# Cached-page attention in a decoder step: logits of the next step made ahead in a second set of PSUM banks, with the loop written out

## The chip, the cores and the metric

One core of a Trainium2 chip runs the whole program. Its engines are TensorE (PE: matrix products and transposes, which write only to the PSUM banks), VectorE (DVE), ScalarE (ACT), GpSimd (POOL) and SyncE (SP). Each runs its own instructions in order and waits for the others by semaphores. SyncE and GpSimd also issue the loads here; sixteen DMA engines move the bytes. The metric is the time of one execution in microseconds on the device; lower is better.

## The reference

The program is one inference step of a decoder of two layers for a prompt of 256 tokens and, beside it, eight sample sequences with 8 new tokens and 1024 cached ones each. Both groups share all weights. The first layer's mixer runs "stick-breaking" attention heads and linear-attention heads side by side. The change lies in the stick-breaking attention of the eight sample sequences, which reads cached K and V rows through a page table (8 pages of 128 rows for each sequence, 8 heads of 64):

```
def sb_mixer(q, k, v, q_base):
    ...
        z = jnp.einsum('bqhd,bkhd->bhqk', qi, k).astype(jnp.float32) * (dh ** -0.5)
        before = k_pos[None, :] < q_pos[:, None]
        log_keep = jnp.where(before, jax.nn.log_sigmoid(-z), 0.0)
        after = lax.cumsum(log_keep, axis=3, reverse=True) - log_keep
        w = jnp.where(before, jnp.exp(jax.nn.log_sigmoid(z) + after), 0.0)
        return jnp.einsum('bhqk,bkhd->bqhd', w.astype(v.dtype), v)
```

So for each query: logits against all keys, a softplus of each, a running sum of these from the last key backwards, an exponential, and the weighted sum of the values.

## The kernel before, in words

The stages of the program run one after the other, each as a block in which every engine has its own list; a block ends when all engines are through. The stage of the change is `stick_sample`. It stands between the prompt's attention (`stick_prompt`) and the linear attention. It treats two sequences at a time in `STEPS` = 4 steps, as a loop of four rounds on every engine (`Fori`).

A step needs 16 pages of K and 16 of V. A page is 128 partitions by 512 float32, 256 KB, and is loaded by a DMA of its own, whose number is read from the page table by the issuing engine (`load_pages`). SyncE loads the first of the two sequences, GpSimd the second. There is one buffer for K and one for V for each of the two (`K[s]`, `VV[s]`), so a group of pages can be loaded only when the last step's has been read: K waits for the logits of the step before (`logit_ready`), V for its products with V (`out_ready`). Both queues issue in order: V of step 0; then for each later step K, V and 8 rows of the new tokens' values (`new_values`). K of step 0 is issued by the stage before.

The chain of a step is this. ScalarE copies the queries into a block layout `QB` and the new keys into `KN`. TensorE makes the logits into PSUM banks 0 to 2 (L1298, and L1302 for the new keys). VectorE copies their positive part (L1372). ScalarE makes the softplus of the absolute value in three passes (L1348 to L1350). VectorE masks, runs the backward sum (L1377), subtracts (L1379) and adds the fill (L1381). ScalarE takes the exponential (L1352). TensorE transposes the weights into banks 3 to 5 (L1310, L1313). ScalarE and VectorE copy them out into `pT` (L1354, L1357, L1384). TensorE multiplies them with V into bank 6 (L1323), once all V pages of the step have landed. VectorE copies the result (L1387), TensorE transposes it in bank 7 (L1328), and VectorE puts it in its place (L1397). There is one buffer `soft` (two planes of 1032 columns) for the chain.

Of the kernel before, what the change touches and what calls it, by code (L numbers as in the profile page):

```python
# [33 lines left out]
PAST = 1024  # L34
PAGE = 128
NPG = PAST // PAGE
# [37 lines left out]
SCALE = 64 ** -0.5  # L74
# [32 lines left out]
def build(nc, io):  # L107
    ctx = ExitStack()
    with ctx:
# [6 lines left out]
        PS = ctx.enter_context(nc.psum_tensor("PS", [P, 8, 512], F32))  # L116
# [1101 lines left out]
        def stick_sample(QT, KTT, V, OT, K, pages):  # L1218
# [7 lines left out]
            with ExitStack() as stage:  # L1226
                def tile(name, shape):
# [12 lines left out]
                KN = OT[:, 4:8, :].rearrange("p k n -> p (k n)")[:, (NPG + 1) * P:(NPG + 1) * P + 8 * LS]\  # L1240
                    .rearrange("p (a k) -> p a k", a=4)
# [10 lines left out]
                def loads_of(eng, s, keys_in, values_in):  # L1252

                    def new_values(g):
                        b = 2 * g + s
                        at = slice(LS * b, LS * b + LS) if isinstance(b, int) else bass.ds(b * LS, LS)
                        eng.dma_start(VN[s], io["new_rows"][0, at, :]).then_inc(values_in.sem, 16)
                    eng.wait_ge(stored.sem, stored.at(0))
                    load_pages(eng, pages, 0, s, VV, io["sb_v"], values_in)
                    new_values(0)  # L1260
                    with eng.Fori(1, STEPS) as g:
                        load_pages(eng, pages, g, s, K, io["sb_kT"], keys_in, (logit_ready.sem, logit_ready.at(0) + g))
                        load_pages(eng, pages, g, s, VV, io["sb_v"], values_in, (out_ready.sem, out_ready.at(0) + g))
                        new_values(g)
# [5 lines left out]
                @block.gpsimd  # L1270
                def _(pool):
                    step = Chain(pool, pool_step)
                    step(pool.memset(QB, 0.0))

                    step(pool.memset(of_query, 0.0))
                    step(pool.affine_select(out=of_query, in_=of_query, compare_op=ALU.not_equal, fill=1.0, base=0,
                                            pattern=[[0, P // LS], [1, LS]], channel_multiplier=-1))
                    step(pool.memset(earlier, 1.0))
                    step(pool.affine_select(out=earlier, in_=earlier, compare_op=ALU.is_gt, fill=0.0, base=0,
                                            pattern=[[-1, LS]], channel_multiplier=1))  # L1280
                    assert step.n == BUILT
                    pool_step.count = step.n

                    loads_of(pool, 1, value_in[0], value_in[1])

                @block.tensor
                def _(pe):
                    pe.wait_ge(pool_step.sem, pool_step.at(BUILT))
                    nc.tensor.matmul(PS[:, 7, 0:LS], of_query, earlier, start=True, stop=True).then_inc(summed.sem, 1)
                    with pe.Fori(0, STEPS) as g:  # L1290

                        for s in (page_in[0], value_in[0]):
                            pe.wait_ge(s.sem, s.at(LOADED) + g * LOADED)
                        pe.wait_ge(seq_ready.sem, seq_ready.at(1) + g)
                        for c in range(2):
                            for s in range(2):
                                for a in range(4):
                                    nc.tensor.matmul(PS[32 * a:32 * a + 32, c, :], QB[:, s, a, :],  # L1298
                                                     K[s][:, 4 * c:4 * c + 4, a, :], start=(s == 0), stop=(s == 1))
                        for s in range(2):  # L1300
                            for a in range(4):
                                mm = nc.tensor.matmul(PS[32 * a:32 * a + 32, 2, 0:LS], QB[:, s, a, :],  # L1302
                                                      KN[:, a, LS * s:LS * s + LS],
                                                      start=(s == 0), stop=(s == 1))
                        mm.then_inc(logit_ready.sem, 1)

                        pe.wait_ge(weight_ready.sem, weight_ready.at(1) + g)
                        for n in range(2):
                            for p in range(4 * n, 4 * n + 4):
                                mm = nc.tensor.transpose(PS[:, 3 + n, (p % 4) * P:(p % 4 + 1) * P],  # L1310
                                                         soft[:, 1, p * P:(p + 1) * P], ident[:])
                            mm.then_inc(turned.sem, 1)
                        nc.tensor.transpose(PS[0:LS, 5, 0:P], soft[:, 1, PAST:W], ident[:]).then_inc(turned.sem, 1)  # L1313
                        for s in (page_in[1], value_in[1]):
                            pe.wait_ge(s.sem, s.at(LOADED_V) + g * LOADED_V)
                        pe.wait_ge(turned_read.sem, turned_read.at(2) + 2 * g)
                        pe.wait_ge(scaled.sem, scaled.at(2) + 2 * g)
                        for s in range(2):
                            for p in range(NPG + 1):
                                for a in range(4):  # L1320
                                    w = pT[:, p, 32 * a:32 * a + 32] if p < NPG else pT[0:LS, p, 32 * a:32 * a + 32]
                                    v = VV[s][:, p, a * P:(a + 1) * P] if p < NPG else VN[s][:, a * P:(a + 1) * P]
                                    mm = nc.tensor.matmul(PS[32 * a:32 * a + 32, 6, s * P:(s + 1) * P], w, v,  # L1323
                                                          start=(p == 0), stop=(p == NPG))
                        mm.then_inc(out_ready.sem, 1)
                        pe.wait_ge(keep_ready.sem, keep_ready.at(1) + g)
                        for s in range(2):
                            mm = nc.tensor.transpose(PS[:, 7, s * P:(s + 1) * P], out_rows[:, s, :], ident[:])  # L1328
                        mm.then_inc(tail_ready.sem, 1)

                @block.scalar
                def _(act):
                    step = Chain(act, act_step)
                    act.wait_ge(pool_step.sem, pool_step.at(BUILT))
                    with act.Fori(0, STEPS) as g:
                        step.loop(g, 2)
                        act.wait_ge(logit_ready.sem, logit_ready.at(0) + g)
                        nc.scalar.activation(KN, KTT[:, :, bass.ds(g * 2 * LS + NPR, 2 * LS)], ACT.Copy)
                        for s in range(2):
                            for hh in range(2):  # L1340
# [3 lines left out]
                                                            QT[rows, :, bass.ds(g * 2 * LS + (NPR + LS * s), LS)],  # L1344
                                                            ACT.Copy)
                        last.then_inc(seq_ready.sem, 1)
                        act.wait_ge(scaled.sem, scaled.at(1) + 2 * g)
                        step(nc.scalar.activation(soft[:, 0, :], z, ACT.Abs, scale=SCALE))  # L1348
                        step(nc.scalar.activation(soft[:, 0, :], soft[:, 0, :], ACT.Exp, scale=-1.0))
                        nc.scalar.activation(soft[:, 0, :], soft[:, 0, :], ACT.Ln, bias=1.0).then_inc(logged.sem, 1)  # L1350
                        act.wait_ge(exponent.sem, exponent.at(1) + g)
                        nc.scalar.activation(soft[:, 1, :], soft[:, 1, :], ACT.Exp).then_inc(weight_ready.sem, 1)  # L1352
                        act.wait_ge(turned.sem, turned.at(1) + 3 * g)
                        nc.scalar.activation(pT[:, 0:4, :].rearrange("p k r -> p (k r)"), PS[:, 3, :], ACT.Copy)\  # L1354
                            .then_inc(turned_read.sem, 1)
                        act.wait_ge(turned.sem, turned.at(3) + 3 * g)
                        nc.scalar.activation(pT[0:LS, NPG, :], PS[0:LS, 5, 0:P], ACT.Copy)\  # L1357
                            .then_inc(turned_read.sem, 1)
                        step.done(STEPS)
# [3 lines left out]
                def _(dve):  # L1363
# [5 lines left out]
                    with dve.Fori(0, STEPS) as g:  # L1369
                        step.loop(g, 3)  # L1370
                        dve.wait_ge(logit_ready.sem, logit_ready.at(1) + g)
                        nc.vector.tensor_scalar(soft[:, 1, :], z, SCALE, 0.0, ALU.mult, ALU.max)\  # L1372
                            .then_inc(scaled.sem, 1)
                        dve.wait_ge(logged.sem, logged.at(1) + g)
# [4 lines left out]
                        step(nc.vector.scalar_tensor_tensor(out=soft[:, 1, :], in0=z, scalar=SCALE,  # L1379
# [3 lines left out]
                        dve.wait_ge(turned.sem, turned.at(2) + 3 * g)  # L1383
                        nc.vector.tensor_copy(pT[:, 4:8, :].rearrange("p k r -> p (k r)"), PS[:, 4, :])\  # L1384
                            .then_inc(scaled.sem, 1)
                        dve.wait_ge(out_ready.sem, out_ready.at(1) + g)
                        nc.vector.tensor_copy(out_rows[:].rearrange("p s n -> p (s n)"), PS[:, 6, 0:2 * P])\  # L1387
                            .then_inc(keep_ready.sem, 1)
                        dve.wait_ge(tail_ready.sem, tail_ready.at(1) + g)
                        for hh in range(2):  # L1390

                            rows = slice(64 * hh, 64 * hh + 64)
                            src = PS[rows, 7, 8 * hh:8 * hh + 1]
                            src = bass.AP(src.tensor, src.offset,
                                          [list(src.ap[0]), [32, 4], [P + 16, 2], [1, LS]])
                            to = OT[rows, 0:4, bass.ds(g * 2 * LS + NPR, 2 * LS)].rearrange("p a (s q) -> p a s q", s=2)
                            nc.vector.tensor_copy(to, src).then_inc(out_read.sem, 1)  # L1397
                        step.done(STEPS)
# [1577 lines left out]
```

## Time and profile before

| | |
|---|---|
| median of 3 runs | 1906.47 us (1903.58 to 1908.2) |
| the profiled execution, its time | 1910.89 us |
| its span, first to last instruction | 1909.3 us |
| TensorE busy, mean granted clock | 1697.0 us (89%), 0.932 |
| VectorE, ScalarE, GpSimd busy | 765.9, 621.1, 118.0 us |
| DMA | 353.09 MB, mean 185 GB/s |
| the stage of the change, in the span | 436.5 to 536.6 us |

The span is the time between the first and the last instruction of the profiled execution; times of rows are counted from its start. TensorE's granted clock is 1.0 at 2.4 GHz and 0.5 at 1.2 GHz. Busy shares are means over the whole program; the stage is read from the rows of its own stretch.

### The profile page before, as it was taken

The numbers are of one execution on the slowest core, as the hardware profiler recorded it, in microseconds if no ns is written. First come the engines' busy times: TensorE is split into PE (matmuls) and PEld (weight loads), VectorE is DVE, ScalarE is ACT, GpSimd is POOL, SyncE is SP. The second block draws the span as 40 slices with busy tenths as digits, with TensorE's granted clock in tenths as the row PEclk, the third lists the DMA queues.
The fourth block names the chain that finished last, engine by engine and source line by source line (L and its number), as shares of the span: only waits on it lengthen the run. The fifth ranks groups of instructions, "written<-read, shape, count | busy, mean of one in ns | idle before, by whom it ended". The sixth has DMA issues, their size and how long they took to land. (4 is left out here: it accounts for less than half of the span.)

```text
span 1909.3 us, 33464 instructions
## 1 busy us (share of the span) xinstructions
PE 1697.0 (89%) x13640; PEld 1480.0 (78%) x13640; DVE 765.9 (40%) x1027; ACT 621.1 (33%) x920; POOL 118.0 (6%) x242
## 2 busy tenths in 40 slices
PE   5999999974569999999999999779977576999999
PEld 3999999952356899999999999754454244699999
DVE  2444445243234444435444453200047454344433
ACT  3333334332211333424333334401046233143332
POOL 0000000013300000000000000103200222000000
PEclk9999999997767999999999999969979787999999
DMA  9596436368933554344753456425342464354430
GB/s 385 212 283 252 172 138 263 135 253 306 348 117 114 223 199 152 137 172 185 301 221 146 164 185 237 172 86 149 115 150 101 148 205 147 147 207 155 155 133 28
DMA packets 72414, 353.09 MB, mean 185 GB/s; under 512 B 11567, under 2 KB 36927, under 8 KB 56416
## 3 DMA queue, kind: packets, MB, share of 16 engines
q1 hardware_dynamic: 60880, 316.91, 44.5%
q0 software_dynamic: 11264, 33.76, 5.6%
q8 instruction: 96, 1.57, 0.3%
q10 hardware_dynamic: 144, 0.59, 0.1%
q14 instruction: 30, 0.25, 0.0%
HBM read 344.60 MB, written 18.03 MB: 190 GB/s over the span
## 5 line engine op out<-in xcount | busy, mean ns | idle before, releaser
L453 DVE TENSOR_TENSOR sb_Wlow<-sb_ring,sb_Whigh 128x2048 fp32r<-128x2048 f32 x158 | 362.0, 2292 | 411.3 <-ACT sb_Whigh L450 411.3
L450 ACT ACTIVATE sb_Whigh<-sb_ring 128x2048 fp32r<-128x2048 f32 x158 | 301.6, 1910 | 307.9 <-PE PS L541 183.5
L541 PE MATMUL PS<-sb_Hhigh,sb_Whigh 128*128 128x320 f32 x1344 | 226.0, 310 | 0.7 <-DVE sb_Wlow L453 0.7
L541 PE MATMUL PS<-sb_Hlow,sb_Whigh 128*128 128x320 f32 x1344 | 224.4, 309 | 0.0
L541 PE MATMUL PS<-sb_Hhigh,sb_Wlow 128*128 128x320 f32 x1344 | 224.4, 309 | 0.0
L541 PEld LDWEIGHTS PS<-sb_Hhigh,sb_Whigh 128*128 128x128 f32 x1344 | 203.6, 188 | 3.1 <-issue 2.2
L541 PEld LDWEIGHTS PS<-sb_Hlow,sb_Whigh 128*128 128x128 f32 x1344 | 204.1, 188 | 0.0
L541 PEld LDWEIGHTS PS<-sb_Hhigh,sb_Wlow 128*128 128x128 f32 x1344 | 204.1, 188 | 0.0
L645 ACT ACTIVATE sb_H<-PS 128x320 f32<-128x320 f32 x88 | 38.5, 438 | 408.3 <-PE PS L541 396.1
L688 DVE TENSOR_TENSOR sb_H<-sb_H,PS 128x320 f32<-128x320 f32 x88 | 42.9, 488 | 243.2 <-ACT sb_H L645 243.2
L541 PE MATMUL PS<-sb_Ghigh,sb_Whigh 128*128 128x320 f32 x704 | 119.1, 309 | 0.0
L541 PE MATMUL PS<-sb_Ghigh,sb_Wlow 128*128 128x320 f32 x704 | 118.9, 309 | 0.0
L541 PE MATMUL PS<-sb_Glow,sb_Whigh 128*128 128x320 f32 x704 | 118.8, 309 | 0.0
L2027 PE MATMUL PS<-sb_C,sb_w 128*128 128x512 f32 x256 | 113.8, 604 | 0.5 <-DVE sb_VC L2120 0.5
L541 PEld LDWEIGHTS PS<-sb_Glow,sb_Whigh 128*128 128x128 f32 x704 | 107.2, 188 | 0.0
L541 PEld LDWEIGHTS PS<-sb_Ghigh,sb_Wlow 128*128 128x128 f32 x704 | 107.2, 188 | 0.0
L541 PEld LDWEIGHTS PS<-sb_Ghigh,sb_Whigh 128*128 128x128 f32 x704 | 107.1, 188 | 0.0
L2027 PEld LDWEIGHTS PS<-sb_C,sb_w 128*128 128x128 f32 x256 | 48.9, 193 | 60.7 <-issue 59.7
L749 PE MATMUL PS<-sb_OT,sb_ring 128*128 128x320 f32 x256 | 73.9, 453 | 4.2 <-PEq L1418 3.3
L316 PE MATMUL PS<-sb_ring,sb_silu_c 128*32 128x128 f32 x2304 | 72.4, 281 | 0.3 <-ACT sb_ada_rows L325 0.3
L316 PEld LDWEIGHTS PS<-sb_ring,sb_silu_c 128*32 128x32 f32 x2304 | 63.5, 113 | 10.5 <-issue 9.1
L749 PEld LDWEIGHTS PS<-sb_OT,sb_ring 128*128 128x128 f32 x256 | 50.9, 200 | 26.5 <-issue 7.8
(416 smaller groups left out, 1870.5 us busy)
## 6 DMA issues: line engine op xcount, KB each, us to landing
sb_ring<-w_slots SPq DMA_DIRECT2D x119, 2048.0 KB, 8.4
sb_s_K<-sb_kT SPq DMA_DIRECT2D x32, 256.0 KB, 5.9
sb_s_K<-sb_kT POOLq DMA_DIRECT2D x32, 256.0 KB, 5.7
sb_s_V<-sb_v SPq DMA_DIRECT2D x32, 256.0 KB
sb_s_V<-sb_v POOLq DMA_DIRECT2D x32, 256.0 KB, 5.5
sb_KS<-slc_kT SPq DMA_DIRECT2D x64, 128.0 KB, 2.6
sb_C<-cmp_k POOLq DMA_DIRECT2D x32, 128.0 KB, 2.7
sb_C<-cmp_k SPq DMA_DIRECT2D x32, 128.0 KB, 2.6
```

Of the source, the lines that this page charges most:

```text
L316: mm = nc.tensor.matmul(PS[32 * m:32 * m + 32, ADA_BANK[a][0], ada_place(a)], silu_c32[:, k, :], ring[:, r, k, m * P:(m + 1) * P], start=( ...
L450: nc.scalar.activation(Ws[0][:, b], columns, ACT.Copy).then_inc(high_done.sem, 1)
L453: nc.vector.tensor_tensor(Ws[1][:, b], columns, Ws[0][:, b], ALU.subtract).then_inc(low_done.sem, 1)
L541: mm = nc.tensor.matmul(to, Ws[w][:, b, q % KT, i, :], ins[x][:, q, :], start=(first and (w, x) == PASSES[0] and q == tiles[0]), stop=(las ...
L645: nc.scalar.activation(S[:, p % 2, :], PS[:, 2 * (p % 2), 0:NT], ACT.Silu)\
L688: nc.vector.tensor_tensor(S[:, p % 2, :], S[:, p % 2, :], PS[:, 2 * (p % 2) + 1, 0:NT], ALU.mult)\
L749: mm = nc.tensor.matmul(PS[:, 4 * half + m, 0:NT], ring[:, r, k, m * P:(m + 1) * P], OT[:, k, :], start=(k == 0), stop=(k == KT - 1))
L2027: mm = nc.tensor.matmul(PS[:, 2 * i + m, :], w1[:, i, m, a, :], C[i][:, :, :, a, :], start=(a == 0), stop=(a == 7))
```

## The change

The loop over the four steps is written out on every engine, and the order of the pieces is changed. Two sets of PSUM banks take turns by the step's number: 0 to 2 and 3 to 5; the transposes of the weights go to banks 6 and 7 always. The products with V and the last transposes go to the first two banks of the step's own set, whose logits have been read. `QB` and `KN` are doubled (the second `QB` lies in the buffer `gated_rows`, the second `KN` behind the first). `soft`, `pT` and the page buffers stay single.

- The loading queues issue V0, K1, then K2 V1, K3 V2, V3 (the number is the step), with the waits as they were.
- TensorE runs logits 0, values 0, logits 1, then logits 2, values 1, logits 3, values 2, values 3. "Values" stands for the transposes, the products with V and the last transposes of a step.
- ScalarE makes the queries of steps 0 and 1 first, then for each step the softplus, the queries of the step after next, and the exponential with its copies.
- VectorE runs for each step the exponents and the copy of the transposes, the positive part of the next step's logits (from step 1 on ahead of this step's last copies), and the last copies.

The diff, cut to its core:

```diff
-                QB = free[:, 2 * W:2 * W + 256].rearrange("p (s a r) -> p s a r", s=2, a=4)
+                QBs = [q.rearrange("p (s a r) -> p s a r", s=2, a=4) for q in
+                       (free[:, 2 * W:2 * W + 256], gated_rows[:].rearrange("p i m n -> p (i m n)"))]
...
-                BUILT = 5
-                z = PS[:, 0:3, :].rearrange("p a n -> p (a n)")[:, 0:W]
+                BUILT = 6
+
+                def z(g):
+                    b = 3 * (g % 2)
+                    return PS[:, b:b + 3, :].rearrange("p a n -> p (a n)")[:, 0:W]
...
+                    def keys(g):
+                        load_pages(eng, pages, g, s, K, io["sb_kT"], keys_in, (logit_ready.sem, logit_ready.at(g)))
+
+                    def values(g):
+                        load_pages(eng, pages, g, s, VV, io["sb_v"], values_in, (out_ready.sem, out_ready.at(g)) if g else None)
+                        new_values(g)
                     eng.wait_ge(stored.sem, stored.at(0))
-                    load_pages(eng, pages, 0, s, VV, io["sb_v"], values_in)
-                    new_values(0)
-                    with eng.Fori(1, STEPS) as g:
-                        load_pages(eng, pages, g, s, K, io["sb_kT"], keys_in, (logit_ready.sem, logit_ready.at(0) + g))
-                        load_pages(eng, pages, g, s, VV, io["sb_v"], values_in, (out_ready.sem, out_ready.at(0) + g))
-                        new_values(g)
+                    values(0)
+                    keys(1)
+                    for g in range(1, STEPS):
+                        if g + 1 < STEPS:
+                            keys(g + 1)
+                        values(g)
...
                 # GpSimd
-                step(pool.memset(QB, 0.0))
+                    for q in QBs:
+                        step(pool.memset(q, 0.0))
...
                 # TensorE
+                    def logits(g):
+                        QB, KN, b = QBs[g % 2], KNs[g % 2], 3 * (g % 2)
                         for s in (page_in[0], value_in[0]):
                             pe.wait_ge(s.sem, s.at(LOADED) + g * LOADED)
-                        pe.wait_ge(seq_ready.sem, seq_ready.at(1) + g)
+                        pe.wait_ge(seq_ready.sem, seq_ready.at(g + 1))
+                        if g >= 2:
+                            pe.wait_ge(out_read.sem, out_read.at(2 * g - 2))
...
+                    logits(0)
+                    values(0)
+                    logits(1)
+                    for g in range(1, STEPS):
+                        if g + 1 < STEPS:
+                            logits(g + 1)
+                        values(g)
...
                 # ScalarE
+                    queries(0)
+                    queries(1)
+                    for g in range(STEPS):
+                        softplus(g)
+                        if g + 2 < STEPS:
+                            queries(g + 2)
+                        weights(g)
...
                 # VectorE
+                    scores(0)
+                    for g in range(STEPS):
+                        exponents(g)
+                        turns(g)
+                        if g and g + 1 < STEPS:
+                            scores(g + 1)
+                        outs(g)
+                        if g == 0:
+                            scores(1)
```

What the functions hold, in the order of the chain: `queries` the copies into `QB` and `KN`, with a wait for the logits of step g-2 (`logit_ready`) from step 2 on; `scores` the positive part, with a wait for the transposes of the step before (`turned`); `softplus` the three passes; `exponents` mask, sum, subtraction and fill; `weights` the exponential and ScalarE's two copies into `pT`, the first with a wait for the step before's products (`out_ready`); `turns` VectorE's copy into `pT`, with the same wait; `outs` the copies of the result.

## Rows read from the trace of the kernel before

**Rows 1.** Windows: length, busy PE, PEld, DVE, ACT, POOL; PEclk; DMA share; GB/s.
```profile
core 0: us, PE busy (x) PEld busy (x) DVE busy (x) ACT busy (x) POOL busy (x), PEclk, DMA share, GB/s
436.50:461.50 25.00, 12.97 (x154) 7.47 (x158) 6.15 (x8) 7.19 (x16) 9.84 (x20) 0.66 0.94 335
...
464.00:489.00 25.00, 12.77 (x205) 8.14 (x203) 7.12 (x11) 6.13 (x11) 9.85 (x19) 0.73 0.98 345
489.00:511.50 22.50, 11.73 (x201) 7.73 (x201) 6.03 (x7) 6.14 (x11) 8.32 (x16) 0.77 1.01 364
...
525.50:536.60 11.10, 8.53 (x155) 6.66 (x155) 1.53 (x4) 1.65 (x3) 0.00 (x0) 0.71 0.01 4
```

**Rows 2.** Timeline of SyncE's issues: start us, us, engine, line, operation, tiles, count.
```profile
446.28 9.02 SPq L1032 DMA_DIRECT2D sb_s_K<-sb_kT  x8
463.43 8.04 SPq L1032 DMA_DIRECT2D sb_s_V<-sb_v  x8
...
473.52 8.78 SPq L1032 DMA_DIRECT2D sb_s_K<-sb_kT  x8
...
511.42 8.04 SPq L1032 DMA_DIRECT2D sb_s_V<-sb_v  x8
```

**Rows 3.** GpSimd's issues: V0, V1, K2 (ns min/median/max, first to last); new rows.
```profile
L1032 POOL DMA_DIRECT2D sb_s_V<-sb_v x8: 537/537/554, 438.6 to 446.6; - x8
...
L1032 POOL DMA_DIRECT2D sb_s_V<-sb_v x8: 537/537/539, 463.9 to 471.8; - x8
...
L1032 POOL DMA_DIRECT2D sb_s_K<-sb_kT x8: 537/537/560, 474.2 to 482.8; - x8
...
472.44 0.52 POOL L1257 DMA_DIRECT2D sb_V<-new_rows  x1
...
520.43 0.52 POOL L1257 DMA_DIRECT2D sb_V<-new_rows  x1
```

**Rows 4.** Issue to landing, GpSimd's K2 pages, then all loads of new rows.
```profile
DMA to landing us min/median/max: 5.6/5.7/5.8
...
DMA to landing us min/median/max: 5.5/6.0/6.2
```

**Rows 5.** Timeline, single operations of the chain; in brackets the idle time before.
```profile
438.79 5.81 PE L1298 MATMUL PS<-sb_s_K,sb_H 128*32 128x512 f32 x32 [0.79 <-ACT sb_H L1343]
...
457.30 0.93 ACT L1343 ACTIVATE sb_H<-sb_QT 64x32 f32 x4
...
463.29 0.42 DVE L1387 COPY sb_s_out<-PS 128x256 f32<-128x256 f32 x1 [6.13 <-PE PS L1323]
...
464.48 3.64 PE L1298 MATMUL PS<-sb_s_K,sb_H 128*32 128x512 f32 x32 [0.27 <-issue]
...
468.32 1.23 DVE L1372 TENSOR_SCALAR sb_H<-PS 128x1032 f32<-128x1032 f32 x1 [3.45 <-PE PS L1302]
...
489.17 3.64 PE L1298 MATMUL PS<-sb_s_K,sb_H 128*32 128x512 f32 x32 [1.26 <-DMA sb_s_K<-sb_kT]
...
525.22 1.06 ACT L1352 ACTIVATE sb_H<-sb_H 128x1032 f32<-128x1032 f32 x1 [4.05 <-DVE sb_H L1381]
...
529.09 3.32 PE L1323 MATMUL PS<-sb_s_V,sb_OT 128*32 128x128 f32 x64 [0.57 <-DVE sb_OT L1384]
...
532.70 1.96 PE L1323 MATMUL PS<-sb_s_V,sb_OT 128*32 128x128 f32 x64
...
535.07 0.42 DVE L1387 COPY sb_s_out<-PS 128x256 f32<-128x256 f32 x1 [6.03 <-PE PS L1323]
...
536.15 0.47 DVE L1397 COPY sb_OT<-PS 64x64 f32 x2 [0.66 <-PE PS L1328]
```

**Rows 6.** Timeline, GpSimd's memset at the stage's start.
```profile
435.83 0.31 POOL L1273 MEMSET sb_H<- 128x256 f32 x1 [20.45 <-POOLq L1040]
```

**Rows 7.** Windows of 2 us: weight loads, then the fastest of page loads.
```profile
430.00:432.00 2.00, 0.53 (x3) 0.21 (x2) 1.40 (x2) 0.00 (x0) 0.00 (x0) 1.00 1.06 451
...
472.00:474.00 2.00, 0.00 (x0) 0.00 (x0) 1.13 (x2) 0.80 (x1) 0.90 (x2) 0.50 1.06 408
```

More of the change, by code:

```diff
@@ L1333, in _, with queries @@
                     step = Chain(act, act_step)
[L1334 to L1338, printed above, removed]
+                    def queries(g):
+                        QB, KN, at = QBs[g % 2], KNs[g % 2], 2 * LS * g + NPR
+                        if g >= 2:
+                            act.wait_ge(logit_ready.sem, logit_ready.at(g - 1))
+                        nc.scalar.activation(KN, KTT[:, :, at:at + 2 * LS], ACT.Copy)
                         for s in range(2):
@@ L1343, in _ @@
                                 last = nc.scalar.activation(QB[rows, s, :, c:c + LS],
-                                                            QT[rows, :, bass.ds(g * 2 * LS + (NPR + LS * s), LS)],
-                                                            ACT.Copy)
+                                                            QT[rows, :, at + LS * s:at + LS * s + LS], ACT.Copy)
                         last.then_inc(seq_ready.sem, 1)
-                        act.wait_ge(scaled.sem, scaled.at(1) + 2 * g)
@@ L1348, in _, with softplus, weights @@
-                        step(nc.scalar.activation(soft[:, 0, :], z, ACT.Abs, scale=SCALE))
+                    def softplus(g):
+                        act.wait_ge(scaled.sem, scaled.at(2 * g + 1))
+                        step(nc.scalar.activation(soft[:, 0, :], z(g), ACT.Abs, scale=SCALE))
                         step(nc.scalar.activation(soft[:, 0, :], soft[:, 0, :], ACT.Exp, scale=-1.0))
                         nc.scalar.activation(soft[:, 0, :], soft[:, 0, :], ACT.Ln, bias=1.0).then_inc(logged.sem, 1)
-                        act.wait_ge(exponent.sem, exponent.at(1) + g)
+                    def weights(g):
+                        b = 3 * (g % 2)
+                        act.wait_ge(exponent.sem, exponent.at(g + 1))
@@ L1355, in _ @@
                             .then_inc(turned_read.sem, 1)
-                        act.wait_ge(turned.sem, turned.at(3) + 3 * g)
-                        nc.scalar.activation(pT[0:LS, NPG, :], PS[0:LS, 5, 0:P], ACT.Copy)\
+                        act.wait_ge(turned.sem, turned.at(3 * g + 3))
+                        nc.scalar.activation(pT[0:LS, NPG, :], PS[0:LS, b + 2, 0:P], ACT.Copy)\
                             .then_inc(turned_read.sem, 1)
-                        step.done(STEPS)
+                    act.wait_ge(pool_step.sem, pool_step.at(BUILT))
@@ L1368, in _, with scores, exponents @@
                     step(nc.vector.tensor_scalar(fill[:], mask[:], -1.0, -NEG, ALU.add, ALU.mult))
[L1369 to L1372, printed above, removed]
+                    def scores(g):
+                        dve.wait_ge(logit_ready.sem, logit_ready.at(g + 1))
+                        if g:
+                            dve.wait_ge(turned.sem, turned.at(3 * g))
+                        nc.vector.tensor_scalar(soft[:, 1, :], z(g), SCALE, 0.0, ALU.mult, ALU.max)\
                             .then_inc(scaled.sem, 1)
-                        dve.wait_ge(logged.sem, logged.at(1) + g)
+                    def exponents(g):
+                        dve.wait_ge(logged.sem, logged.at(g + 1))
                         step(nc.vector.tensor_tensor(soft[:, :, PAST:W], soft[:, :, PAST:W], rep(mask[:], 1, 2),
@@ L1378, in _ @@
                                                           backwards(soft[:, 1, :]), 0.0, ALU.add, ALU.add))
-                        step(nc.vector.scalar_tensor_tensor(out=soft[:, 1, :], in0=z, scalar=SCALE,
+                        step(nc.vector.scalar_tensor_tensor(out=soft[:, 1, :], in0=z(g), scalar=SCALE,
                                                             in1=soft[:, 0, :], op0=ALU.mult, op1=ALU.subtract))
@@ L1382, in _, with turns @@
                             .then_inc(exponent.sem, 1)
-                        dve.wait_ge(turned.sem, turned.at(2) + 3 * g)
-                        nc.vector.tensor_copy(pT[:, 4:8, :].rearrange("p k r -> p (k r)"), PS[:, 4, :])\
+                    def turns(g):
+                        dve.wait_ge(turned.sem, turned.at(3 * g + 2))
+                        if g:
+                            dve.wait_ge(out_ready.sem, out_ready.at(g))
+                        nc.vector.tensor_copy(pT[:, 4:8, :].rearrange("p k r -> p (k r)"), PS[:, 7, :])\
@@ L1385, in _, with outs @@
                             .then_inc(scaled.sem, 1)
-                        dve.wait_ge(out_ready.sem, out_ready.at(1) + g)
-                        nc.vector.tensor_copy(out_rows[:].rearrange("p s n -> p (s n)"), PS[:, 6, 0:2 * P])\
+                    def outs(g):
+                        b = 3 * (g % 2)
+                        dve.wait_ge(out_ready.sem, out_ready.at(g + 1))
+                        nc.vector.tensor_copy(out_rows[:].rearrange("p s n -> p (s n)"), PS[:, b, 0:2 * P])\
                             .then_inc(keep_ready.sem, 1)
-                        dve.wait_ge(tail_ready.sem, tail_ready.at(1) + g)
+                        dve.wait_ge(tail_ready.sem, tail_ready.at(g + 1))
+                        at = 2 * LS * g + NPR
```

38 lines of the change are left out of this document (20 added, 18 removed).

## The prediction

> **What bounds the kernel now.** I read the windows view first, cut where the page loads of this stage start and stop, then SyncE's order of issues, then GpSimd's, then the chain of the single operations. The stage runs from 436.5 to 536.6 us of the span. In its middle, from 464.0 to 511.5 us, the DMA share is 0.98 to 1.01 while TensorE works for about half the time: two steps of K and V pages there are paid by the loads [rows 1]. One group (K or V of a step, 16 pages of 256 KB) is 4.19 MB. In the last 11.1 us no page moves any more: only products and copies are left. The loads are issued in the order V0 K1 V1 K2 V2 K3 V3, alternately into the two buffers [rows 2], so while one buffer waits to be read, the other fills. GpSimd's half is the later one: eight issues of V1 start there from 463.9 to 471.8, those of K2 from 474.2 to 482.8, with 1.2 us from the end of the small load of new rows (472.44 + 0.52) to the next group [rows 3]. A page lands 5.7 us after the end of its issue, the new rows 6.0 us after [rows 4]. Checked on K2: 482.8 + 0.54 + 5.7 = 489.0, and the logits that wait for it start at 489.17, by a wait on that DMA [rows 5].
>
> **The change, step by step.** The computation of a step is the same, operation for operation. What moves is the order on every engine, and on the two loading queues that order becomes V0 K1 K2 V1 K3 V2 V3. There are still only one K buffer and one V buffer for each of the two sequences. On the two queues K2 stands directly behind K1 and needs the logits of step 1 done; V3 stands directly behind V2 and needs the products of step 2 done. At both places nothing else is queued that could use the DMA engines. I follow the path with the rows' durations, on the clock of the profiled execution; "values" are the products with V.
>
> (a) One more memset of 128x256 ahead of GpSimd's count, in front of the first product: the one there takes 0.31 us [rows 6], and each is waited for. Its bounds are 0 and 0.4; I take 0.4.
>
> (b) Step 0 stays as it is. Logits of step 1 end at 468.32 now (start of the copy behind them), so at 468.7. In the kernel before, V1 had started loading at 463.43 [rows 2]; now SyncE and GpSimd both stand at K2 until 468.7 with V1 behind it.
>
> (c) K2 on GpSimd: 0.6 us after release (463.29 to 463.9), eighth issue 8.6 us later at 477.9, landed at 477.9 + 0.54 + 5.7 = 484.1 [rows 3 to 5].
>
> (d) Logits of step 2, which now precede the values of step 1 on TensorE, wait for that. TensorE has idled some 15 us, and the trace has such a start: the first logits, granted 0.5 (1.2 GHz), took 5.81 us, against 3.64 us behind other work [rows 5]. With the small products behind them 6.0, hence 490.2. If it is quicker by 2.2 us nothing is won, because V1 decides next.
>
> (e) V1: behind K2 at 478.4 + 1.2 = 479.6; eighth issue at 487.5, new rows issued 0.6 later, landed at 488.1 + 0.52 + 6.0 = 494.6. Values of step 1: 529.09 to 535.07 is 6.0 us [rows 5], so 500.6.
>
> (f) K3: the queue reaches it at 488.6 + 1.2 = 489.8, logits of step 2 release it at 490.2 + 0.6 = 490.8; eighth issue at 499.4, its end at 500.0.
>
> (g) V2: reached at 501.2, released at 500.6 + 0.6 = 501.2; new rows issued 8.55 us later, landed 6.5 us after that: 516.3. Logits and transposes of steps 3 and 2 lie beside this load: K3 lands at 505.6, 6.0 and about 3 us later they are through.
>
> (h) Values of step 2: 522.3. Only then may V3 be loaded: from release to landed it is 520.43 + 0.52 + 6.0, less 511.42 (SyncE's first issue) and the 0.14 us that SyncE needs behind a release (463.29 to 463.43): 15.7 us [rows 2 to 5], so 538.0. In the kernel before this wait cost little, because K3 was still on its way when V3 was released.
>
> (i) The softplus chain of step 3 hides here: vector work 4.05 us [rows 5] behind the copies of step 2 at 523.9, then exponential, transposes and copies, ready near 532. So 6 us of overlap are won and not used: the values wait for V3. They end at 544.0, and the copies behind them (535.07 to 536.62) make 545.6.
>
> The stage ended at 536.6, so the sum is +9.0 us: about 5 from V1's place behind K2, about 4 more from V3's load standing alone, less the part of step 3's chain that no longer stands at the end. No row after this stage shows a wait that could take it up; the next block starts when all engines are through.
>
> Costs that the trace does not show. The rate of the four groups K2 to V2: my count gives 47.0 us for 16.8 MB; the best long stretch, 364 GB/s [rows 1], gives 46.1, and 335 GB/s, the mean of V0 and K1, gives 50.1. So -1 to +3 us, and I keep the count, which is nearest to the stretch with both queues full. The clock: values wholly at 2.4 GHz save some 1.3 us twice (the first 64 products take 3.32 us, begun at the lower level, the 64 of the second sequence 1.96), wholly at 1.2 GHz they cost as much: -2.6 to +2.6, and I take the mixed 6.0 that all steps show. Loops written out: the back edge costs TensorE 0.27 us of issue [rows 5], at most 1 us over three edges and mostly under the loads; fixed page places could shorten GpSimd's issues, but V0, which has them already, starts eight in 8.0 us (438.6 to 446.6), V1 in its loop in 7.9 [rows 3]. Longer code could cost; that is a rival. The copies for the queries of step g+2 (four of the five take 0.93 us) move to a place between the softplus and an exponential that waits 4.05 us for VectorE, and so are hidden [rows 5]; without that cover they would cost some 1 us a step. The added waits for banks and for pT name work that is done steps earlier; behind them stand copies of the same engine that need the same step's products anyway, so I cost them at nothing, and at one semaphore's 0.1 to 0.2 us each if not.
>
> **Rivals.** First, the loads go faster when K2, V1, K3 and V2 stand in one unbroken row. Weight loads reach 451 GB/s here, page loads 408 in their best 2 us [rows 7]. At 451 a group takes 9.3 us; with 2 us allowed for the way behind a start from nothing, K2 lands at 480.6 (469.3 + 9.3 + 2), logits of step 2 end at 486.6, V1 lands at 489.9, K3 at 499.2, V2 at 508.5; values of step 2 end at 514.5, V3 lands at 526.4 (0.6 + 9.3 + 2), and the stage ends at 534.0. That is -2.6 us, 1903.9 us by the median: not slower. It decides from 9.8 us a group, 427 GB/s held over all five. Against it stand the best long stretch of page loads (364) and GpSimd's own issues, which need 8.6 to 9.1 us a group and 1.2 between two. The Trainium skill (DMA: Bandwidth & Descriptors, Specifications) names 435 GB/s as the fabric's ceiling; by it a group would take an estimated 9.6 us and this rival would end near -1 us. The page loads of this trace have not come up to it. Second, the code: four copies of the loop bodies on five engines must be brought in while the DMA engines are full. If a stall lasts as long as a page's way, 5.7 us, two or three of them on the loading queues or TensorE add 11 to 17 us: +20 to +26, about 1929 us. Against it: the prompt's attention just before runs written-out code beside the loads of K0 without stalls. Third, the chain of operations is what bounds the steps: the logits leave the chain of steps 1 to 3 and the stage gets shorter by three times 3.64 plus the small products, 11.5 us, 1895 us. The DMA share of rows 1 speaks against it, and so does V3's load, which cannot start before step 2 is through.
>
> **How the numbers follow.** The profiled execution took 1910.89 us with a span of 1909.3; with the sum it would be 1919.9. The median of the runs is 1906.47, lower than this execution, and I add the 9.0 to it: 1915.5. A difference of 0.2%, 3.8 us, is about what a measurement tells from none, so slower starts at 1910.3 and faster ends at 1902.7. Chances: the forecast 0.70, in 1911 to 1921 by the bounds above (-1 -2.6 -1 below; +3 +2.6 above); fast loads 0.12; code 0.10; the chain as bound 0.05; the rest, spread, 0.03. Fast loads mostly end within 0.2%, code is slower: slower 0.81, same 0.13, faster 0.06. To leave out no more than 0.2, the range takes in a part of fast loads and of code: 1908 to 1922.
>
> **What would show it.** In the changed kernel: SyncE's and GpSimd's first K2 issue right behind the logits of step 1 and some 5 us of nearly idle DMA before it; logits of step 2 starting on a wait for K pages about 15 us later; values of step 1 waiting for V; a second idle stretch of the DMA of some 6 us between V2 and V3; values of step 3 starting on a wait for V, with the softplus of step 3 long done; the next block 9 us later. It is wrong if V2 lands before 510 us, if V3 is not the last wait, or if engines idle where neither a load nor another engine releases them.

## The result, and the profile after

The changed kernel is slower: 1920.25 us median (1914.81 to 1933.18, 8 runs) against 1908.79 us (1903.58 to 1912.29, 8 runs), a ratio of 1.0067 with a 95% interval of [1.0037, 1.0097]. In a second series it took 1923.32 us (9 runs) against 1908.8 (18 runs), ratio 1.0078 [1.0050, 1.0106]. The forecast was 1915.5 in 1908 to 1922; the first median lies in that range, the second above it.

In every kernel below "the stage" runs from SyncE's first issue in it to SyncE's first load of the next block.

| | before | after | second trace of before | second trace of after |
|---|---|---|---|---|
| span of the profiled execution, us | 1909.3 | 1921.2 | 1909.5 | 1921.6 |
| mean granted clock of TensorE | 0.932 | 0.926 | 0.932 | 0.922 |
| start of the stage | 436.55 | 438.72 | 436.29 | 435.22 |
| length of the stage | 100.43 | 108.87 | 100.27 | 110.64 |
| from its end to the end of the span | 1372.3 | 1373.6 | 1372.9 | 1375.7 |

So of the 11.9 us between the first two spans, 8.4 lie in the stage (predicted: 9.0), 2.2 ahead of it and 1.3 behind it, where the code is the same.

The page of after first: its span, TensorE's row, and the queue that brings in code (packets, MB, share of the DMA engines).

```profile
span 1921.2 us, 33274 instructions
...
PE 1699.1 (88%) x13640; PEld 1479.1 (77%) x13640; DVE 765.4 (40%) x1027; ACT 620.9 (32%) x920; POOL 117.5 (6%) x243
...
q8 instruction: 101, 1.65, 0.3%
```

The work is the same, and the written-out code is 5 packets more (101 against 96). Next, SyncE's issues in after, which answer to [rows 2].

```profile
438.72 8.06 SPq L1032 DMA_DIRECT2D sb_s_V<-sb_v  x8
...
448.16 30.07 SPq L1032 DMA_DIRECT2D sb_s_K<-sb_kT  x16
479.00 8.07 SPq L1032 DMA_DIRECT2D sb_s_V<-sb_v  x8
...
490.88 8.45 SPq L1032 DMA_DIRECT2D sb_s_K<-sb_kT  x8
502.24 8.02 SPq L1032 DMA_DIRECT2D sb_s_V<-sb_v  x8
...
524.88 8.41 SPq L1032 DMA_DIRECT2D sb_s_V<-sb_v  x8
```

The second row is K1 and K2 in one: sixteen issues need some 17 us, and the row lasts 30, for the queue stands between them. V1, which SyncE issued at 463.43 before, comes at 479.00. The timeline of the engines shows the places where the path waits; the last bracket is the idle time of that engine and its releaser. These lines answer to [rows 5].

```profile
470.66 0.54 POOL L1032 DMA_DIRECT2D sb_s_K<-sb_kT  x1 [11.48 <-PE PS L1317]
...
485.23 5.30 PE L1313 MATMUL PS<-sb_s_K,sb_H 128*32 128x512 f32 x32 [15.27 <-DMA sb_s_K<-sb_kT]
...
496.23 3.21 PE L1340 MATMUL PS<-sb_s_V,sb_OT 128*32 128x128 f32 x64 [4.46 <-DMA sb_V<-new_rows]
...
508.27 5.72 PE L1313 MATMUL PS<-sb_s_K,sb_gated_rows 128*32 128x512 f32 x32 [5.25 <-DMA sb_s_K<-sb_kT]
...
518.57 2.96 PE L1340 MATMUL PS<-sb_s_V,sb_OT 128*32 128x128 f32 x64 [3.34 <-DMA sb_V<-new_rows]
...
525.35 0.56 POOL L1032 DMA_DIRECT2D sb_s_V<-sb_v  x1 [13.65 <-PE PS L1340]
...
533.34 0.69 DVE L1430 COPY sb_OT<-PS 128x512 f32<-128x512 f32 x1 [3.16 <-PE PS L1327]
...
539.41 3.64 PE L1340 MATMUL PS<-sb_s_V,sb_OT 128*32 128x128 f32 x64 [5.89 <-DMA sb_V<-new_rows]
```

TensorE now waits for DMA in every step from step 1 on, and once for 15 us. The weights of step 3 are ready with the copy at 533.34 + 0.69, and its products wait 5.4 us more for V3. Windows of 2 us show when the DMA engines have nothing to do (columns as in [rows 1]; the last two are the DMA share and GB/s).

```profile
466.00:468.00 2.00, 1.79 (x20) 0.59 (x24) 0.18 (x1) 0.00 (x0) 0.00 (x0) 1.00 0.03 8
...
470.00:472.00 2.00, 0.00 (x0) 0.00 (x0) 1.23 (x1) 0.68 (x1) 0.74 (x2) 1.00 0.34 97
472.00:474.00 2.00, 0.00 (x0) 0.00 (x0) 0.00 (x0) 1.94 (x3) 0.88 (x2) 1.00 0.81 277
...
484.00:486.00 2.00, 0.78 (x4) 0.20 (x8) 0.00 (x0) 0.00 (x0) 1.08 (x2) 0.50 1.03 384
...
516.00:518.00 2.00, 0.00 (x0) 0.00 (x0) 0.99 (x1) 0.98 (x1) 0.00 (x0) 1.00 0.41 131
518.00:520.00 2.00, 1.43 (x40) 1.43 (x44) 0.00 (x0) 1.94 (x3) 0.00 (x0) 0.84 0.00 1
...
526.00:528.00 2.00, 0.00 (x0) 0.00 (x0) 1.93 (x3) 0.00 (x0) 0.93 (x2) 1.00 0.87 265
```

There are two idle stretches, 464 to 470.5 and 517 to 525.5, and between them an unbroken row, which from 480 on runs at about 385 GB/s.

### The profile page after: what moved, and what is told of

The parts are those of the page before. It is cut to its first block and busy times, and to the rows that moved or that the text cites. A ratio compares the mean times of both kernels' runs of the same rounds, so it can differ in the third digit from the quotient of the medians.

```text
span 1921.2 us, 33274 instructions
## 1 busy us (share of the span) xinstructions
PE 1699.1 (88%) x13640; PEld 1479.1 (77%) x13640; DVE 765.4 (40%) x1027; ACT 620.9 (32%) x920; POOL 117.5 (6%) x243
```

## The experiments

My theory was that of the forecast: the order of the loads makes the two idle stretches, and they are the loss. The rivals were the old order of the loads with the new order on TensorE, the written-out code, and the place of the chain of operations. Three kernels take these apart, two more take away one wait each, two ask how much of the stage is to be had, and three ran a second time. Times are medians, with ratios to the kernel before in the same series, where its median was 1908.6 to 1908.8 us. The length of a stage is that of one trace.

**The code written out, the orders on the queues, TensorE and VectorE as before.** The two bank sets, the doubled `QB` and `KN` and ScalarE's new order stay. In after:

```diff
-                    keys(1)
                     for g in range(1, STEPS):
-                        if g + 1 < STEPS:
-                            keys(g + 1)
+                        keys(g)
                         values(g)
...
-                    logits(0)
-                    values(0)
-                    logits(1)
-                    for g in range(1, STEPS):
-                        if g + 1 < STEPS:
-                            logits(g + 1)
+                    for g in range(STEPS):
+                        logits(g)
                         values(g)
...
-                        if g and g + 1 < STEPS:
+                        outs(g)
+                        if g + 1 < STEPS:
                             scores(g + 1)
-                        outs(g)
-                        if g == 0:
-                            scores(1)
```

> Written out, two bank sets and doubled query blocks as in the changed kernel; only the order on the load queues, TensorE and VectorE is that of the kernel before. Theory (the order costs, through the single page buffers): the stage takes 100.4 us as before, plus 0.4 for the second memset, so 100 to 101, and the whole program is within 1 us of the kernel before. Rival (written-out code or the banks cost): the stage stays above 104 us and the program is 3 us or more slower than before.

It took 1915.1 us (12 runs), ratio 1.0037 [1.0014, 1.0060]: 6.5 us more than before, where the theory had at most 1 and the rival 3 or more. The stage is 103.4 us, 3.0 more than before, between the 100 to 101 expected and the rival's 104. The step where they part is K2: it lands 1.4 us later after the start than before, and the logits behind it took 5.34 us instead of the 3.64 of [rows 5]. TensorE had idled 2.79 us ahead of them, not 1.26, and their mean granted clock was 0.68, not 1.00.

```profile
494.66 5.34 PE L1311 MATMUL PS<-sb_s_K,sb_H 128*32 128x512 f32 x32 [2.79 <-DMA sb_s_K<-sb_kT]
```

All other steps agree to 0.5 us and TensorE idles nowhere without a releaser, so the written-out code does not stall in the stage. Of after's extra time in the stage, the new order makes the greater part (103.4 to 108.9), and the small part (100.4 to 103.4) is this late and slow group of products, seen in one trace. In the whole program the order's part is less clear: 6.5 of the 11.5 us come with this kernel already, some 3.5 of them outside the stage, and the intervals of the two ratios overlap. Its median clock was 0.927, that of before 0.932. This stage began at 440.62; in the traces of all kernels it began between 435.2 and 440.6, in after itself at 438.72 and 435.22, so a late start is no mark of the code.

**Only the loads' order back, TensorE's kept.** The first half of the same edit:

> The changed kernel with the load order of before (V1 K2 V2 K3 V3) and the new order on TensorE (logits 2 ahead of values 1). Theory: now V2 waits for values 1, which wait for K2 and logits 2, with K3 stuck behind V2; the loads idle some 10 us in each of two steps: the stage takes about 130 us, the program about 30 us more than before. Rival (the order on the load queues alone is what makes the changed kernel slow): stage 100 to 104 us, program within 4 us of before.

1943.91 us (4 runs), ratio 1.0177 [1.0138, 1.0216]; the stage is 125.75 us, 4 us under the 130 expected. On the queues K3 now stands behind V2, V2 needs the products of step 1, and these stand behind the logits of step 2 on TensorE:

```profile
465.79 8.03 SPq L1032 DMA_DIRECT2D sb_s_V<-sb_v  x8
...
475.21 8.04 SPq L1032 DMA_DIRECT2D sb_s_K<-sb_kT  x8
...
504.27 8.43 SPq L1032 DMA_DIRECT2D sb_s_V<-sb_v  x8
...
514.13 8.04 SPq L1032 DMA_DIRECT2D sb_s_K<-sb_kT  x8
...
530.73 5.14 PE L1311 MATMUL PS<-sb_s_K,sb_gated_rows 128*32 128x512 f32 x32 [25.68 <-DMA sb_s_K<-sb_kT]
```

V2 is issued 29 us after K2 began, since it waits for products that TensorE now does after the logits of K2; K3 follows 10 us later, and TensorE idles 25.7 us for it. So with one buffer of each kind TensorE's new order makes the queues' new order necessary: the loads' order alone is not the fault, the pair is. The fourth combination, the new order of the loads with the old one on TensorE, was not run.

**V3's pages left out.**

```diff
-                        load_pages(eng, pages, g, s, VV, io["sb_v"], values_in, (out_ready.sem, out_ready.at(g)) if g else None)
+                        if g + 1 < STEPS:
+                            load_pages(eng, pages, g, s, VV, io["sb_v"], values_in, (out_ready.sem, out_ready.at(g)) if g else None)
+                        else:
+                            eng.wait_ge(out_ready.sem, out_ready.at(g))
                         new_values(g)
...
```

> The changed kernel without the V pages of the last step (its products read those of step 2; its new rows are still loaded after values 2): part of the loads is left out. Theory (V3, loaded alone after values 2, is the last wait): values 3 start when the transposes are copied, 5 us sooner; stage 104 us against 108.9, program 5 us less than the changed kernel. Rival (the softplus chain of step 3 ends last and V3 lies beside it): stage 108 to 109, no gain.

1917.57 us (10 runs), ratio 1.0042 [1.0016, 1.0068]; stage 102.84 us, 6.0 less than after. The last products now start behind VectorE's copy, with no DMA in between:

```profile
534.55 3.12 PE L1343 MATMUL PS<-sb_s_V,sb_OT 128*32 128x128 f32 x64 [0.66 <-DVE sb_OT L1433]
```

So V3's load, alone on the DMA engines, costs 6 us of the 8.4, and the softplus chain of step 3 is what would end last behind it, as step (i) had it. In the kernel before, V3 was not the last wait either: the last products waited for VectorE's copy there (529.09 in [rows 5]).

**A second buffer for V**, in two weight slots of the ring whose fetches move to the stage's end, so that V2 and V3 need not wait for the products just before them:

```diff
-                        load_pages(eng, pages, g, s, VV, io["sb_v"], values_in, (out_ready.sem, out_ready.at(g)) if g else None)
...
+                        load_some(eng, pages, g, s, range(8), v_of(g, s), io["sb_v"], values_par[g % 2],
+                                  (out_ready.sem, out_ready.at(need)) if need else None)
...
+                    values(1, 0)
...
+                    values(2, 1)
+                    values(3, 2)
```

The second number of `values` is the count of steps whose products must be done (`need`).

> The changed kernel, same orders, but V pages of even steps go to a second buffer (two slots of the weight ring whose loads are moved to the end of this stage). V3 then waits for values 1, not values 2. Theory (the two places where a load stands behind its own buffer are the loss): the second idle stretch of the DMA goes, step 3 is then bound by its softplus chain; stage about 102.5 us, 6.4 less than the changed kernel, program some 2 us above before. Rival (loads, not waits, are the bound): stage 107 to 109.

This missed: 1926.33 us (6 runs), ratio 1.0097 [1.0063, 1.0131], and a stage of 107.8 us where 102.5 was expected; it lies in the rival's 107 to 109. The second idle stretch is gone (in windows of 3 us the DMA engines move 362 to 399 GB/s from 475 to 526), yet values 2 start 85.0 us after the stage's start, against 79.85 in after:

```profile
522.68 3.64 PE L1387 MATMUL PS<-sb_ring,sb_OT 128*32 128x128 f32 x64 [7.12 <-DMA sb_V<-new_rows]
...
538.42 2.65 PE L1387 MATMUL PS<-sb_s_V,sb_OT 128*32 128x128 f32 x64 [0.66 <-DVE sb_OT L1477]
```

The last load that they need was issued on GpSimd at 508.73 and arrived 13.4 us after the end of that issue; the like one of after took 6.9 us (511.17 + 0.52 to 518.57). What is different is that V3, 16 pages, now follows at once on both queues and shares the DMA engines. The bytes agree: up to the start of values 2, counted from 469, this kernel moved 19.5 MB and after 16.9, where the four groups K2 to V2 have 16.8.

```profile
469.00:522.68 53.68, 20.73 (x280) 10.26 (x268) 13.53 (x16) 14.16 (x20) 23.22 (x43) 0.72 1.01 364
```

and in after:

```profile
469.00:518.57 49.57, 20.69 (x284) 10.04 (x276) 13.53 (x16) 12.53 (x19) 18.30 (x34) 0.76 0.94 341
```

Taking away a wait for a buffer let a later load compete with the one on the path. Then the exponents of step 3, behind the copies of step 2 on VectorE, end last.

**Four spare pages of K for each sequence**, so that half of K2 can be loaded before the logits of step 1:

```diff
-                        if g + 1 < STEPS:
-                            keys(g + 1)
-                        values(g)
...
+                    keys(2, 0, 1)
+                    keys(2, 1, 2)
+                    values(1, 1)
```

The second number of `keys` is the half, the third the count of steps whose logits must be done.

> The changed kernel, same orders, but K has room for four more pages of each sequence (one slot of the weight ring, whose load is moved to the end of the stage), so that the first half of K2 waits for logits 0 and not for logits 1. Theory (the first idle stretch, K2 behind logits 1 with V1 behind it, costs by itself): it shrinks from 8 us to about 3, the stage takes 105 us, 3 to 4 less than the changed kernel. Rival (as with the second V buffer, loads that come sooner only crowd those that are waited for): 108 to 109 us, no gain.

The rival's size came, by another load than it named: stage 109.7 us, 1927.36 us (5 runs), ratio 1.0107 [1.0057, 1.0158]. The first gap did shrink: logits 2 start 41.9 us after the start (46.5 in after), and values 2 end 2.4 us earlier. But from the end of values 2 to V3's landing it took 17.3 us, where in after it took 14.7. Its windows:

```profile
518.90:527.90 9.00, 2.62 (x11) 1.88 (x11) 5.08 (x8) 1.78 (x3) 4.18 (x8) 0.61 0.85 296
527.90:536.30 8.40, 0.00 (x0) 0.03 (x1) 0.36 (x1) 0.15 (x1) 0.67 (x2) 0.50 1.04 413
```

and SyncE's issue at the border of the two:

```profile
527.94 0.36 SPq L263 DMA_DIRECT2D sb_ring<-w_slots  x1
```

That is a 2 MB fetch of weights, which my edit had moved behind V3 on SyncE's queue; GpSimd's half of V3 was still loading. That the gain was lost to this fetch is argued from these rows; no run has the fetch elsewhere. Without the 2.7 us the stage would take some 107, still more than the 105 expected.

**The kernel before once more**, for a second trace:

> The kernel before, unchanged, for a second trace. The first one starts the stage at 436.5 us; the changed kernel and three experiments start it 1.1 to 4.1 us later, with the same code ahead of it and less of TensorE's time at the higher granted clock there. If that is chance of the clock, this trace starts the stage between 437 and 441 us and the stage takes 100 to 102 us. If the written-out kernels really lengthen what runs ahead of them, it starts at 436.5 again.

Stage 100.27 us from 436.29: the first trace was no exception.

**Both spare buffers, the loads in their old order**, and on TensorE transposes of step g, logits of g+1, products of g:

> Both spare buffers (V of even steps, four more K pages for each sequence) in the slots of the weight ring, loads in the order V0 K1 V1 K2 V2 K3 V3, and on TensorE the transposes of a step, the logits of the next, then the products. Theory (logits ahead pay once no load stands behind its own buffer): no idle stretch of the DMA over 3 us before V3; stage 90 to 92 us, program about 10 us less than the kernel before. Rival (the bytes bound the stage: seven groups at 385 GB/s are 76 us, and with start and tail of 9 and 8 us it is 93 to 95): 5 to 7 us less. Second rival (the three weight slots loaded late hold up the next stage): stage as forecast, program within 4 us of before.

1919.38 us (12 runs), ratio 1.0059 [1.0033, 1.0085]; stage 99.7 us, where 90 to 92 was expected: missed. The program is 10.7 us longer although the stage is not, at a median clock of 0.9215 against 0.931. Windows of 4 us show the DMA engines without a gap from 440 to 516; two of them are:

```profile
448.00:452.00 4.00, 0.00 (x0) 0.00 (x0) 2.39 (x2) 2.46 (x7) 1.78 (x4) 0.76 1.04 391
...
484.00:488.00 4.00, 0.00 (x0) 0.00 (x0) 0.00 (x0) 0.00 (x0) 2.15 (x4) 0.50 1.04 388
```

So here the loads are the bound until K2 is in, and from there the chain of operations is. The rows of TensorE for K2 and of VectorE for the positive parts of steps 2 and 3:

```profile
491.12 3.57 PE L1362 MATMUL PS<-sb_s_K,sb_H 128*32 128x512 f32 x16 [8.59 <-DMA sb_ring<-sb_kT]
...
496.62 1.23 DVE L1463 TENSOR_SCALAR sb_H<-PS 128x1032 f32<-128x1032 f32 x1 [13.57 <-PE PS L1366]
...
514.42 1.23 DVE L1463 TENSOR_SCALAR sb_H<-PS 128x1032 f32<-128x1032 f32 x1 [4.19 <-PE PS L1366]
```

A step of the chain takes 17.8 us (496.62 to 514.42) and the last one 22 (to 536.4). My estimate had taken the loads and the chain as overlapping to the end.

**The same, with V0 and half of K1 loaded in the prompt's attention:**

> As the one with both spare buffers, and V of step 0 and the first half of K1 are loaded in the prompt's attention, into the slots whose weights were loaded there before. Theory: the stage is then bound by the chain, some 16 us a step: 82 us, program 18 us less than the kernel before. Rival (bytes: 5.5 groups, 60 us, are hidden, but the clock of TensorE or the late weight slots take back): stage 82, program 8 to 12 us less. Second rival (no gain because the prompt's attention gets longer by these loads): stage start 5 us or more later.

> The kernel with both spare buffers and with V0 and half of K1 loaded in the prompt's attention, once more. Its first trace had a stage of 91.9 us, 8.5 us under the kernel before, but 1379.2 us behind the stage instead of 1372.3, at a mean granted clock of 0.925. Theory (the loss behind the stage is the clock of that execution, no waits): stage 91.5 to 92.5 us again; spans 7 to 11 us below the line 3289.0 - 1484 x clock; the median depends on the clocks granted, 1900 to 1911 us. Rival (the later fetches of three weight slots cost some 7 us behind the stage in every execution): spans at most 3 us below the line, and 1378 us or more behind the stage whatever the clock.

This is the best stage: 91.9 us and in the second trace 94.5 (expected 82; both miss it, and the second misses the 91.5 to 92.5 that I had set for it). The DMA engines still stand still twice, about 464 to 468 and, after the last page, 508 to 512. Logits 3 wait for K3 in both traces; in the first:

```profile
502.73 5.04 PE L1367 MATMUL PS<-sb_s_K,sb_gated_rows 128*32 128x512 f32 x32 [5.41 <-DMA sb_s_K<-sb_kT]
```

The program is not faster: 1910.44 us (12 runs), ratio 1.0004 [0.9980, 1.0029], and 1910.1 us (10 runs), ratio 1.0009 [0.9978, 1.0040]. Behind the stage the first trace took 1379.2 us at a mean clock of 0.925, the second 1366.5 at 0.933 (before: 1372.3 at 0.932). The rival of that run, a fixed loss by the moved fetches, falls with 1366.5. Over 46 runs of the kernel before, span = 3289.0 - 1484 x clock (correlation -0.87); this kernel's runs lie 9.5 and 7.8 us below that line by the median. By this line, which is fitted to another kernel, the stage's gain is there at equal clock, and the runs were granted less clock: 0.925 by the median against 0.931. Why this kernel gets less, I can't say; that stays open.

**The changed kernel once more:**

> The changed kernel once more, for a second trace and more runs. The first trace gave 108.9 us for the stage and a program 11.5 us longer by the medians; over 46 runs of the kernel before, the span goes with the mean granted clock of TensorE as 3289.0 - 1484 x clock (at 0.930: 1908.7). Theory (the loads' order costs 8.4 us in the stage, the rest of the difference is the clock that the run was granted): stage 108 to 109.5 us again, and the spans lie 6 to 10 us above that line at each run's own clock. Rival (the change also costs a few us outside the stage, by its longer code): stage the same, but the spans lie 11 us or more above the line, and the stretch behind the stage is 1376 us or longer at a clock of 0.930 or more.

Stage 110.64 us, 1.1 over the upper bound that I had set. Logits of step 2 start at the same distance from the start (46.3 against 46.5 us); values 2 took 1.2 us longer, at a lower clock (their first 64 products 3.64 us instead of 2.96), and V3 0.9 us longer. The spans lie 5.2 us above the line (6.4 in the first series), a little under the 6 to 10 expected, and far from the rival's 11. The line may allot some of the stage's own loss to the clock, since products that start at the lower clock count in both.

## Why the prediction was right

In the stage, sign, mechanism and size held: +9.0 us predicted, +8.4 and +10.3 measured. For the program the size is in part luck, as said below.

- (a) The second memset is there, 0.31 us ahead of GpSimd's count as in [rows 6].
- (b), (c) K2 stood at the logits of step 1 with V1 behind it: GpSimd's first issue of K2 at 470.66 and the logits at 485.23. Less the 2.2 us by which the stage began later this is 468.5 and 483.1, against 469.3 and 484.2.
- (d) Logits after a long idle time: predicted 5.81, measured 5.30 and 6.16 in the two traces, at a mean granted clock of 0.68 and 0.58. (The 5.81 us of before were granted 0.62 in the mean, not 0.5 throughout.) V1 decided next, as said.
- (e) to (g) Values 1 begin at 494.1 on that scale (predicted 494.6), and values 2 at 516.4 (516.3). The four groups K2 to V2 took 47.9 us from the first issue to the products (47.0 predicted, in bounds of 46.1 and 50.1). The total held, its terms did not: GpSimd issued K2 in 8.0 us, not 8.6, and V1 followed after 0.6, not 1.2, while the last loads of K2, V1, K3 and V2 landed 6.1, 7.5, 8.1 and 6.9 us after the end of their issue, not 5.7 to 6.0. With the DMA share at 1.03 to 1.06, the rate of the loads set the pace and not the issues; that the two differences cancel is luck.
- (h) V3 stood alone. From the end of values 2 to its landing it took 14.7 and 15.6 us (15.7 predicted).
- (i) The weights of step 3 were ready at 534.0, or 531.9 on the stage's scale (predicted near 532), and 5.4 us of overlap went unused (6). The run without V3's pages confirms the size: 6.0 us. The forecast's split of the sum, about 5 from V1's place and about 4 from V3, fits neither that run (2.4 and 6.0) nor its own count (538.0 less 532 is 6).

The bound for the clock was too narrow on the slow side: 64 products with V that were granted 0.50 throughout took 3.64 us (second trace of after), so a step's 128 would take 2.0 us more than the mixed 5.28, not 1.3.

The fast loads failed at their own condition: they needed 427 GB/s, and the unbroken row held some 385 [after's windows], 10.9 us a group. The Trainium skill (DMA: Bandwidth & Descriptors, Specifications) puts the fabric's ceiling at 435 GB/s. The best 2 us of page loads stayed below it, 405 in after and 408 before [rows 7]; the weight loads of [rows 7] show 451 in 2 us, and there the measurement decides. Code stalls did not show in the stage (5 more packets in the whole program, no idle time without a releaser above 1.23 us, against 1.22 before). The chain as the bound did not come either; it became the bound only in the kernel with both spare buffers.

What was off is the step from stage to program. 1915.5 is 4.75 us under the measured 1920.25. Of this, 2.3 is the median of three runs on which I added the sum (1906.47; with more runs 1908.79), and the rest is 3.0 us outside the stage (11.46 between the medians, less 8.4) with 0.6 of the sum on the other side. The forecast had no term for the clock outside the stage, which moves the program by that much. Nor is such a part peculiar to the new order: written out with the old orders, the program was 6.5 us longer with 3.0 in the stage, and with both spare buffers 10.7 us longer with a stage as before. All eight written-out kernels were granted less by the median, 0.920 to 0.928 against 0.931 to 0.932. So 1920.25 holds some us that the forecast's mechanism does not make, and the second series' 1923.32 is above the range. What lowers the clock stays open; no run has the new order in a loop.

## What to carry to other kernels

Moving an operation ahead moves its load ahead too. With one buffer, the load stands at the release of that buffer, and everything behind it in the same queue stands with it; look in the queue for what fed the DMA engines at that moment before, and for the load that is left alone at the end. In these runs a spare buffer did not pay where another load then shared the DMA engines with the one that was waited for. And a median of the whole program can hide or feign what a stage gains: read the granted clock beside it.

## What the runs showed of the hardware

- A start from an idle DMA takes some 8 us to come to rate: 97, 277, 289, 332, 377 GB/s in the five windows of 2 us from 470 to 480 in after (first issue at 470.19), then 368 to 405.
- Loads issued later delay an earlier one: 13.4 us from the end of its issue to landing, with V3 following on both queues, where a load of the same kind took 6.9.
- With the same kernel (the one before, 46 runs) TensorE's mean granted clock lay between 0.925 and 0.940, and the span followed at 1.5 us for 0.001. Differences of 0.2 to 0.6% between kernels are not to be read without that column: one kernel here was 0.59% longer with a stage as before.
